# Sharing the transposed-score copies between two engines and reordering the end of attention in a two-layer encoder

**Profiler page.** One profiled execution on the slowest core, in us unless ns is written; L12 is line 12 of the kernel. 1 busy time (PEld: TensorE's weight loads), 2 busy tenths in 40 slices (PEclk: granted clock), 3 DMA queues, 4 the chain that ended last, 5 costly groups with the idle time before them and its releaser, 6 DMA issues.

```text
span 1352.5 us, 17258 instructions
## 1 busy us (share of the span) xinstructions
PE 1223.8 (90%) x6360; PEld 798.8 (59%) x6360; DVE 579.7 (43%) x1359; ACT 410.4 (30%) x768; POOL 234.2 (17%) x182
## 2 busy tenths in 40 slices
PE   7999989999999998888599999899999989988881
PEld 5877767888875443333177777678887844433320
DVE  4567687332334322221455777743332442321215
ACT  5334437343342110001244343563332411100002
POOL 0314140122201111111012232302221011111100
PEclk9999999999998999899899999999999989998996
DMA  5432220553655999999723322126437479999995
GB/s 209 117 101 87 79 79 32 173 200 109 224 197 204 403 426 423 424 420 408 303 72 99 95 92 86 43 68 204 170 103 295 152 267 407 423 424 425 416 408 201
DMA packets 69406, 306.61 MB, mean 227 GB/s; under 512 B 11968, under 2 KB 11968, under 8 KB 59088
## 3 DMA queue, kind: packets, MB, share of 16 engines
q1 hardware_dynamic: 58192, 281.57, 55.3%
q0 software_dynamic: 10992, 23.25, 4.6%
q10 hardware_dynamic: 144, 0.76, 0.1%
HBM read 290.33 MB, written 23.07 MB: 232 GB/s over the span
## 4 chain that ended last, share of the span: by engine, by line
PE 64%; DMA 13%; DVE 7%; SPq 7%; ACT 4%; issue 3%; DVEq 2%; POOLq 0%; ACTq 0%
PE bank L499 13%; PE bank L501 12%; PE bank L500 12%; PE bank L783 10%; DMA gu<-in_gu_w 9%; PE bank L799 5%; SPq L367 4%; SPq L372 3%; DMA raw<-in_stream 2%; PE bank L639 2%; DVE prob L1284 1%; PE bank L778 1%; PE bank L515 1%; DVEq L1261 1%; PE bank L571 1%
## 5 line engine op out<-in xcount | busy, mean ns | idle before, releaser
L783 PE MATMUL bank<-gu,xgt 128*64 128x512 f32 x1024 | 239.9, 619 | 43.7 <-DMA gu<-in_gu_w 42.0
L499 PE MATMUL bank<-h_hi,w_hi 128*128 128x512 f32 x640 | 253.3, 396 | 8.7 <-DVE w_lo L1164 4.6
L501 PE MATMUL bank<-h_hi,w_lo 128*128 128x512 f32 x640 | 249.5, 390 | 0.0
L500 PE MATMUL bank<-h_lo,w_hi 128*128 128x512 f32 x640 | 249.1, 389 | 0.0
L783 PEld LDWEIGHTS bank<-gu,xgt 128*64 128x64 f32 x1024 | 75.2, 142 | 204.5 <-issue 150.5
L1164 DVE TENSOR_TENSOR w_lo<-raw,w_hi 128x1024 fp32r<-128x1024 f32 x102 | 126.2, 1239 | 146.5 <-ACT w_hi L909 145.3
L499 PEld LDWEIGHTS bank<-h_hi,w_hi 128*128 128x128 f32 x640 | 120.2, 188 | 35.3 <-issue 8.1
L501 PEld LDWEIGHTS bank<-h_hi,w_lo 128*128 128x128 f32 x640 | 120.1, 188 | 25.7
L500 PEld LDWEIGHTS bank<-h_lo,w_hi 128*128 128x128 f32 x640 | 120.3, 188 | 23.7
L909 ACT ACTIVATE w_hi<-raw 128x1024 fp32r<-128x1024 f32 x102 | 107.5, 1054 | 59.5 <-PE bank L501 56.2
L799 PE MATMUL bank<-dn,zt 128*64 128x512 f32 x512 | 116.9, 598 | 6.3 <-ACT zt L1123 2.8
(11 more groups left out here) (175 smaller groups left out, 1607.2 us busy)
## 6 DMA issues: line engine op xcount, KB each, us to landing
gu<-in_gu_w SPq DMA_DIRECT2D x18, 4096.0 KB, 34.0
raw<-in_stream SPq DMA_DIRECT2D x112, 512.0 KB, 3.6
dn<-in_dn_w SPq DMA_DIRECT2D x18, 2048.0 KB, 34.9
gu<-in_gu_w SPq DMA_DIRECT2D x32, 1024.0 KB, 14.9
dn<-in_dn_w SPq DMA_DIRECT2D x20, 1024.0 KB, 19.5
gu<-in_gu_w SPq DMA_DIRECT2D x32, 512.0 KB, 5.0
swp<-pj SPq DMA_DIRECT2D x136, 64.0 KB, 2.4
dn<-in_dn_w SPq DMA_DIRECT2D x16, 512.0 KB, 5.6
```

The source lines that it names most:

```text
L499: mm(dst, ah, bh, start=start, stop=False)
L500: mm(dst, ah, bl, start=False, stop=False)
L501: return mm(dst, al, bh, start=False, stop=stop)
L783: last = mm(bank[b][e * CAP:(e + 1) * CAP, :], xgt[:, x_s, k, e * CAP:(e + 1) * CAP], gu[w_s][:, e, k, :], start=k == 0, stop=k == KD - 1)
```

**Starting point.**

| | us |
|---|---|
| median of 3 runs | 1350.69 |
| lowest to highest | 1349.64 to 1354.27 |
| the profiled execution, its own time | 1354.27 |
| span of the profiled execution | 1352.5 |
| PE busy | 1223.8 (90%) |
| DVE busy | 579.7 (43%) |
| ACT busy | 410.4 (30%) |
| POOL busy | 234.2 (17%) |

**Task.**

```python
for l in range(DEPTH):
    h = rms_norm(x, attn_norm_g[l])
    proj = h @ w_in[l]                      # q, k, v of branches A and B, and two gates
    ya = banded_attention(qa, ka, va, 128, a_sink[l])   # A: 8 heads, window
    for gi, (win, dil) in enumerate(((128, 1), (512, 4), (2048, 16))):   # B: 4 heads each
        o, lse = dilated_attention(qg, kg, vg, win, dil)
    yb = sum of the three o, weighted by softmax of their lse
    merged = sigmoid(gate_a) * (ya @ w_branch_a[l]) + sigmoid(gate_b) * (yb @ w_branch_b[l])
    x = x + merged @ w_out[l]
    x = x + hier_moe(rms_norm(x, ffn_norm_g[l]), ...)   # 32 experts, top 2
return rms_norm(x, final_norm_g)
```

**Modification.** In branch B's steps, the copy of bank 5 (h = 1) moves from ScalarE to VectorE, as it is done in branch A's steps; ScalarE keeps bank 4 and bank 6. The semaphore ptd_ok counts all 24 steps of a layer, and transposes and values of branch B wait for it too. In ORDER, the split of tile NQ moves from behind the scores of step 23 to behind the transposes of step 21; gate 0 moves from the end of step 21 to behind the transposes of step 22, and gate 1 from behind the last values to behind the transposes of step 23. The end of the list was transpose 21, values 20, gate 0, transpose 22, values 21, transpose 23, values 22, values 23, gate 1; it becomes transpose 21, split, values 20, transpose 22, gate 0, values 21, transpose 23, gate 1, values 22, values 23.

```diff
--- before.py
+++ after.py
@@ -90,15 +90,15 @@
 
     for u in range(NSTEP_A, STEPS):
         order.append(("transpose", u))
+        if u == STEPS - 3:
+            order.append(("split", NQ))
+        if u >= STEPS - 2:
+            order.append(("gate", u - STEPS + 2))
         if u > NSTEP_A:
             order.append(("values", u - 1))
         if u + 3 < STEPS:
             order.append(("scores", u + 3))
-        if u == STEPS - 4:
-            order.append(("split", NQ))
-        if u == STEPS - 3:
-            order.append(("gate", 0))
-    order += [("values", STEPS - 1), ("gate", 1)]
+    order.append(("values", STEPS - 1))
     assert nxt == NQ and not waiting
     return order
 
@@ -551,7 +551,7 @@
                     before = [w for w in ORDER[:ORDER.index(("turn", i))] if w[0] == "transpose"]
                     if before:
 
-                        pe.wait_ge(ptd_ok, l * NSTEP_A + len(before))
+                        pe.wait_ge(ptd_ok, l * STEPS + len(before))
                     for t in range(TT):
                         last = nc.tensor.transpose(bank[5][:, t * P:(t + 1) * P], vt[:, n % 2, t * P:(t + 1) * P], ident)
                     last.then_inc(vt_ok, 1)
@@ -590,6 +590,7 @@
                     if u > NSTEP_A:
 
                         pe.wait_ge(pta_ok, l * STEPS + u)
+                        pe.wait_ge(ptd_ok, l * STEPS + u)
                     if u == NSTEP_A:
 
                         pe.wait_ge(pj_act, (l + 1) * NQ)
@@ -615,8 +616,7 @@
 
                 def values(u, l=l):
                     pe.wait_ge(pta_ok, l * STEPS + u + 1)
-                    if u < NSTEP_A:
-                        pe.wait_ge(ptd_ok, l * NSTEP_A + u + 1)
+                    pe.wait_ge(ptd_ok, l * STEPS + u + 1)
                     t = u % TT
                     pair = u // TT
                     if u in NEEDS:
@@ -1000,8 +1000,7 @@
                     if u < NSTEP_A:
                         run(pt[u % 2][:, 0, 0:width(u)], bank[4][:, 0:width(u)], ACT.Copy).then_inc(pta_ok, 1)
                     else:
-                        for h in range(2):
-                            run(pt[u % 2][:, h, 0:T], bank[4 + h][:, :], ACT.Copy)
+                        run(pt[u % 2][:, 0, 0:T], bank[4][:, :], ACT.Copy)
                         run(pt[u % 2][:, :, T:MB], bank[6][:, :].rearrange("p (h n) -> p h n", h=2), ACT.Copy).then_inc(pta_ok, 1)
 
                 def copy_o(pair, l=l):
@@ -1288,7 +1287,7 @@
                     dve.wait_ge(tr_ok, l * STEPS + u + 1)
                     need(dve, pv_ok, l * STEPS + max(0, u - 1))
                     t = u % TT
-                    n = (min(TT, t + 2) - max(0, t - 1)) * P
+                    n = (min(TT, t + 2) - max(0, t - 1)) * P if u < NSTEP_A else T
                     v.tensor_copy(pt[u % 2][:, 1, 0:n], bank[5][:, 0:n]).then_inc(ptd_ok, 1)
 
                 def copy_o(pair, l=l):
@@ -1319,8 +1318,7 @@
                     elif what == "split":
                         split_lo(l, i)
                     elif what == "transpose":
-                        if i < NSTEP_A:
-                            copy_pt(i)
+                        copy_pt(i)
                         if i + 1 < STEPS:
                             normalise(i + 1)
                     elif what == "gate":
```

**Forecast.** It took TensorE's progress to set the pace: 5.2 us opened against 1.67 filled, 3.5 per layer, plus 0.7 for VectorE's load, makes 2 x 4.2 = 8.4 us and a forecast of 1359.0 us, range 1354.0 to 1363.0.

**Effect.** The kernel now needs 0.91% more time.

The changed kernel takes 1364.91 us (median; 1358.25 to 1369.43), against 1352.51 us before on the same chip: ratio 1.0091, 95% interval 1.0068 to 1.0113, which is 12.3 us slower (9.2 to 15.3; microseconds worked out from the ratio). Before the result, the kernel before had been timed at 1350.69 us, 1.8 us less. The profiled execution took 1365.34 us with a span of 1363.5 us, 11.0 us above that of before.

A forecast was written before the change was run, and what follows sets the result against it.

The forecast's parts named there:

- only 1.67 us per layer could be filled: End of branch B's steps, layer 0: TensorE's idle 1.18, 0.29 and 0.20 us is all the new order can fill.
- the transposes of step 22 would wait 2.3 us: After the change, bank 5's copy (0.69 us) and normalising on VectorE delay transpose 22 to near 229.2: idle 2.3 us.
- gate 0 would then wait 0.7 us for its weights: Gate 0 needs w_hi and w_lo until about 231.4, against transposes ending near 230.7: idle 0.7 us.
- the branch projection would wait 2.2 us for o_lo: Gate 1 no longer hides copying out the output: last values end at 241.63, o_lo at 243.85, a 2.2 us wait.
- VectorE's copies would slow the earlier steps by 0.7 us per layer: Earlier B steps: VectorE's extra 0.69 us in each leaves almost no slack, estimated at 0.7 us more per layer.
- the sum of 8.4 us: Whole kernel: 3.5 us per layer net of gaps plus 0.7 for earlier steps, 2 x 4.2 = 8.4 us slower.
- The strongest way to not slower: VectorE's copies fit its gaps, step 22 waits little, the later weight stream absorbs the rest: 1350.5 us; within 0.3% chance 0.13.

**Why the prediction was right in direction and too small.**

**The main cause.** The new order of the two gate projections makes the kernel slower; the copy on VectorE hardly matters. The order alone made it 10.4 us slower (8.0 to 12.7), the copy alone 2.3 us (0.7 to 3.9), both together 12.3 us. Most of it is gate 1, the second gate projection: putting it alone back behind the last values brought the changed kernel to within 3.0 us of before, and moving it alone in the kernel before cost 7.7 us. It had hidden the copying of the attention output out of PSUM, which the next projection needs; without it TensorE stands idle 2.54 us in layer 0 and 2.50 in layer 1.

**That only 1.67 us per layer could be filled** was right. The waits of 1.18, 0.29 and 0.20 us before gate 0, the transposes of step 23 and the last values vanished and nothing else was gained.

**That the transposes of step 22 would wait 2.3 us** for VectorE: right in mechanism and nearly in size, 2.04 us in both layers. Without VectorE's copy the wait was still 1.25 us, so the copy makes up 0.8 of it.

**That gate 0 would then wait 0.7 us for its weights**: none in layer 0, where the slow transposes ahead of it took the time, and 0.8 us in layer 1.

**That the branch projection would wait 2.2 us for o_lo**: it waited 2.54 and 2.50; the hand-over from VectorE to TensorE, some 0.4 us, had not been counted.

**That VectorE's copies would slow the earlier steps by 0.7 us per layer** was too much. From the values of step 16 to those of step 20 the changed kernel took 17.83 us (205.40 to 223.23 us) against 17.69 before; with the copy alone moved, the part from the first values of branch B to the first branch projection grew by 0.2 and 0.3 us.

**The step that failed** is the sum of 8.4 us, which let each wait cost its own length and put nothing for TensorE's clock. The lengths were nearly right, 7.8 us in place of 8.4. "The end of attention" is here, for both layers together, the time from the first values of branch B to the output projection. With the two gaps filled by useless matmuls its clock read 1.00 behind both, and it was 7.8 us longer than before. In the changed kernel it was 10.2 us longer, and TensorE's granted clock averaged 0.66 over four microseconds behind the 2.04 us gap in layer 0, and 0.65 behind the 2.50 us gap in layer 1, where before it was 1.00. The missing term is thus 2.4 us in the profiled executions: 0.8 at the slow transposes and gate 0 of layer 0, and 1.6 in layer 1's loop of branch and gate projections, which took 110.6 us in place of 109.0 with the gaps filled. With only the order changed, that loop took 110.5 us in both layers.

By the measured times the fillers made 4.6 us of difference, 12.3 against 7.7, with intervals that overlap. The granted clock averaged over whole executions points the same way: 0.9630 in the changed kernel (24 executions), 0.9658 with the fillers (6) and 0.9665 before (23). As an estimate, (0.9658 - 0.9630) x 1363 x 2 = 7.6 us more at half clock, which at full load costs half of that, 3.8 us. This is a rough number: it covers all stages, the six executions with fillers spread from 0.961 to 0.969, and the two profiled ones both read 0.965.

A second part of the miss is the base. The forecast was built on 1350.7 us for the kernel before, which measured 1352.5 us beside the changed one. From there the sum of 8.4 would have given 1360.9, inside the range; the 3.9 us on top took the measured time past the upper end of 1363.0. Of these the traces show 2.4 as the clock's; the rest is within the interval of the measurement (9.2 to 15.3 us slower).

The Trainium skill, in "TensorE: Matmul & The Clock Gate" under "What's actually happening", says that a monitor sets the clock by how busy TensorE has been, and that "the default state is throttled, and activity releases the throttle". By that, the trace agrees: every window of low clock shown here lies behind a gap, and with useless work in the gap the clock stayed at 1.00 in the profiled execution. The same section says that the point of the change differs between runs of one kernel. That could be why one gap has a drop behind it and its twin has none: in the changed kernel's profiled execution the 2.54 us gap of layer 0 was followed by 1.00 and the 2.50 us gap of layer 1 by 0.65. No run here shows the clock behind the same gap in two executions of one kernel.

**The strongest way to not slower**, VectorE's copies fitting their gaps and the weight stream absorbing the rest: neither held in full. The copies did fit the gaps of the earlier steps (0.14 us lost from step 16 to step 20), but step 22 waited 2.04 us. And nothing was given back later: from the output projection to the next layer's attention, and from there to the end, the profiled execution was no shorter than before.

**Open** are amounts of 2 to 3 us. The copy alone costs 2.3 us by the measured times and 0.5 at the end of attention in its trace; gate 1 alone costs 7.7 and 4.3. All that lies outside the end of attention took between 1051.6 and 1058.3 us in the eight profiled executions (1056.1 before), so one trace of each kernel can't place so small an amount.

**What to carry to other kernels.**

Before moving a filler block of matmuls to close a small wait, look at what it hides where it stands. Here a 5.5 us gate projection hid a chain of two PSUM copies (2.2 us and the hand-overs), and moving it filled 0.2 us and opened 2.5. And on a TensorE that is otherwise full, price a new gap at its length and a possible half-clock stretch on top: behind gaps of 2.04 to 2.54 us it cost 0.8 to 1.6 us where it came, and it did not always come.

**What the runs showed of the hardware.**

A gap as short as 2.04 us, in a TensorE that had been busy without a pause for the 20 us before it (204.7 to 224.7 us), was followed by a stretch at 1.2 GHz: the transposes right behind the gap took 1.50 us for eight in place of 1.09. The gap of 2.5 us before the first branch projection was followed by half clock in both layers with only the order changed, in one of the two in the changed kernel, and in neither with gate 1 alone moved. With two matmuls in the gap whose result nobody reads, the profiled execution had no half clock there, and the kernel was 7.7 us above before with them and 12.3 without, the intervals overlapping.
